# A tile's fourth mixed result one step behind its set, the last Ln and Exp ahead of the statistics, and affine parts one step sooner in the tail

## What was changed

`mixed(i)` now names the sets that `dve_mix` takes in step i: those that ended in step i - 2, but the fourth set of a B tile (j = 3) those that ended in step i - 1. The count of the semaphore follows the same list. On ScalarE the statistics of the O units of step NST - 2 move from step NST - 1 to step NST, where they stand behind the last set's Ln and Exp. On VectorE the affine parts from step NST + 3 on belong to the O units of one step before, not of two.

```diff
@@ -503,6 +503,10 @@
 
         return STEPS[i] if 0 <= i < NST and STEPS[i]["last"] else None
 
+    def mixed(i):
+
+        return [st for st in (ended(i - 2), ended(i - 1)) if st and not held(st) and st["i"] == i - (1 if (st["kind"], st["j"]) == ("B", 3) else 2)]
+
     def setkey(st):
         return (st["kind"], st["j"], st["r"] if st["kind"] == "d16" else st["T"], st["H"])
 
@@ -675,8 +679,7 @@
         if i < NST:
             for t in (m_sc, m_ex, m_mk, m_pv):
                 t.add(i)
-        st = ended(i - 2)
-        if st and not held(st):
+        for st in mixed(i):
             m_mix.add(setkey(st))
             if st["kind"] != "B":
                 m_mo[mbuf(setkey(st))].add(setkey(st))
@@ -1204,7 +1207,7 @@
                 e.wait_ge(m_mix.sem, f - 1)
                 e.wait_ge(m_pv.sem, m_pv.at[i])
                 e.activation(out=MD[f % 2][:, :], in_=bankD[:, :], func=AF.Identity, bias=esink[:, st["j"]:st["j"] + 1]).then_inc(m_ao.sem, 1)
-            for u in units(i - 1):
+            for u in (() if i == NST - 1 else units(i - 2) + units(i - 1) if i == NST else units(i - 1)):
                 if u[0] == "O" and u[3] % 2:
                     s = ostat[obuf[u]][0:rows(u)]
                     z = xr[obuf[u]][0:rows(u)]
@@ -1519,13 +1522,12 @@
                 dve_unit(e, u)
             if i + 2 < NST:
                 dve_mask(e, STEPS[i + 2])
-            st = ended(i - 2)
-            if st and not held(st):
+            for st in mixed(i):
                 dve_mix(e, st)
             st = ended(i)
             if st:
                 dve_final(e, st)
-            for u in units(i - 2):
+            for u in (units(i - 2) if i < NST + 3 else units(i - 1)):
                 if u[0] == "O" and u[3] % 2:
                     s, z = ostat[obuf[u]][0:rows(u)], xr[obuf[u]][0:rows(u)]
                     if u == OUTB[0]:
```

## The program it belongs to

```python
# mixer A: 8 heads, windows (128,1), (512,4), (2048,16), merged by their denominators
# mixer B: 8 query and 2 KV heads, window 128, one learned sink for each head
ob = num / (den + exp(sink - m))                    # num = sum of p * v, den = sum of p
mix = concat([oa * silu(ga), ob * silu(gb)], -1)
out = einsum('bse,ed->bsd', mix, w_o)
z = ALPHA * x + out
y = (z - mean(z)) * rsqrt(var(z) + 1e-5) * ln_g + ln_b
```

## Where the time went without the edit

| quantity | value |
|---|---|
| time, median of 3 runs | 993.29 us (991.59 to 1002.72) |
| profiled execution, its own time | 993.37 us |
| span of the slowest core in it (core 5) | 991.8 us |
| spans of all cores | 976.2 to 991.8 us |
| mean granted TensorE clock, core 5 | 0.929 of full speed |
| PE busy | 822.2 us (83%) |
| DVE busy | 625.3 us (63%) |
| ACT busy | 610.7 us (62%) |
| output projection matmuls L927, 512 of them | 125.7 us busy, 29.0 us idle before them, of which 18.2 us before DVE's L1506 |
| 865 to 900 us: PE busy, DVE busy, ACT busy, clock | 23.41, 27.30, 17.54 us of 35, 0.80 |
| 900 to 935 us | 29.48, 26.73, 23.13 us of 35, 0.90 |
| 960 to 992 us | 15.45, 21.80, 9.81 us of 32, 0.77 |

### Profiler output for the unedited kernel

The page is one execution under the profiler, slowest core; times in us unless marked ns, Lnnn a source line. Parts: engine busy times, 40 slices in busy tenths (PEclk is TensorE's granted clock), DMA queues, the critical chain, the costliest instruction groups (busy, mean ns, idle before and its releaser), DMA issues.

```text
span 991.8 us, 25236 instructions; the slowest of 8 cores (976.2 to 991.8 us)
## 1 busy us (share of the span) xinstructions
PE 822.2 (83%) x8860; PEld 478.0 (48%) x8860; DVE 625.3 (63%) x1282; ACT 610.7 (62%) x993; POOL 51.8 (5%) x80
## 2 busy tenths in 40 slices
PE   2896999669989789798798899999898887869864
PEld 1663656435646447466374464544453433424322
DVE  0232465565875777677656465567666787787686
ACT  1463568547767666576767777867766446556652
POOL 2000000102000110010000000000000000000000
PEclk9998999979999989799799999999999789979888
DMA  9998264667784786765453415617342656642443
GB/s 159 181 192 186 70 130 77 108 133 128 163 167 86 142 138 133 171 124 123 96 144 99 104 53 102 221 62 217 98 145 96 176 114 154 132 153 81 136 153 126
DMA packets 137431, 130.81 MB, mean 132 GB/s; under 512 B 61036, under 2 KB 117756, under 8 KB 135388
## 3 DMA queue, kind: packets, MB, share of 16 engines
q1 hardware_dynamic: 106396, 104.12, 37.8%
q0 software_dynamic: 30912, 25.07, 19.3%
HBM read 115.61 MB, written 37.83 MB: 155 GB/s over the span
## 4 chain that ended last, share of the span: by engine, by line
PE 52%; DMA 14%; DVE 11%; issue 11%; ACT 8%; SPq 2%; DVEq 0%; ACTq 0%; POOL 0%; POOLq 0%
PE ps L920 18%; PE ps L932 11%; PE ps L927 8%; PE scores L956 5%; PE ps L990 4%; DMA arena<-c_ktab 4%; DMA xT_sb<-xT 3%; DMA arena<-ca 3%; PE ps L1004 3%; DMA t_v<-arena 2%; ACT arena L1140 2%; DVE arena L1534 2%; SPq L1739 1%; DVE arena L1447 1%; PE ps L813 1%
## 5 line engine op out<-in xcount | busy, mean ns | idle before, releaser
L920 PE MATMUL ps<-xT_sb,arena 128*128 128x512 bf16 x1024 | 263.2, 406 | 39.3 <-DMA xT_sb<-xT 18.2
L1140 ACT ACTIVATE arena<-scores 128x1024 bf16<-128x1024 f32 (+1 forms) x236 | 237.5, 1016 | 44.1 <-PE scores L956 43.2
L1447 DVE TENSOR_TENSOR arena<-arena 128x1024 bf16<-128x1024 bf16 (+1 forms) x236 | 159.6, 682 | 69.6 <-ACT arena L1140 68.4
L920 PEld LDWEIGHTS ps<-xT_sb,arena 128*128 128x128 bf16 x1024 | 97.6, 102 | 163.6 <-issue 75.8
L932 PE MATMUL ps<-arena,xT_sb 128*128 128x128 bf16 x2560 | 159.3, 222 | 8.1 <-DMA arena<-wA 3.2
L932 PEld LDWEIGHTS ps<-arena,xT_sb 128*128 128x128 bf16 x2560 | 147.7, 99 | 18.8 <-issue 16.3
L927 PE MATMUL ps<-arena 128*128 128x512 bf16 x512 | 125.7, 398 | 29.0 <-DVE arena L1506 18.2
L990 PE MATMUL ps<-arena 128*64 128x128 bf16 (+1 forms) x1616 | 102.3, 244 | 20.1 <-DVE arena L1447 10.5
L956 PE MATMUL scores<-arena 64*128 64x128 bf16 (+1 forms) x1616 | 109.9, 253 | 8.5 <-ACT arena L1140 6.2
L1129 ACT COPY arena<-ps 128x512 f32<-128x512 f32 x64 | 37.6, 587 | 127.4 <-PE ps L920 124.8
L1004 PE MATMUL ps<-arena 128*64 128x256 bf16 (+2 forms) x904 | 96.4, 290 | 7.4 <-DVE arena L1464 2.8
(11 more groups left out here) (153 smaller groups left out, 840.4 us busy)
## 6 DMA issues: line engine op xcount, KB each, us to landing
arena<-ca SPq DMA_DIRECT2D x48, 256.0 KB, 5.6
arena<-x SPq DMA_DIRECT2D x21, 512.0 KB, 5.5
y<-arena SPq DMA_DIRECT2D x21, 512.0 KB, 3.2
arena<-c_CS SPq DMA_DIRECT2D x16, 512.0 KB, 8.4
xT_sb<-xT POOLq DMA_DIRECT2D x8, 1024.0 KB, 14.6
pkva<-arena SPq DMA_DIRECT2D x32, 256.0 KB, 4.3
arena<-t_v SPq DMA_DIRECT2D x15, 512.0 KB, 5.8
arena<-ca POOLq DMA_DIRECT2D x48, 128.0 KB, 6.2
```

What stands on the lines that cost most here:

```text
L920: mm = e.matmul(bank[:, :], lhsT=w[:, kc, c:c + 128], rhs=rhs, start=(kc == 0), stop=(kc == 7))
L1140: e.activation(out=pT[i % 3][:, :, lo:], in_=scores[i % 2][:, :, lo:], func=AF.Exp, scale=0.125).then_inc(m_ex.sem, 1)
L1447: e.tensor_tensor(out=p, in0=p, in1=m, op=ALU.mult).then_inc(m_mk.sem, 1)
```

## Timing with the edit

Run time went down by 1.0%.

The changed kernel takes 985.17 us (median of 7 runs), the kernel before, timed beside it, 993.29 us. The ratio is 0.9898, 95% interval 0.9865 to 0.9932: 8.1 us less by the medians, about 10 by the ratio, with an interval of 7 to 13. The ratio leaves out one of the seven executions of the changed kernel, of 1033.28 us, in which the cores of one die ran at a lower clock.

What follows compares the result with a forecast made beforehand. The prediction took TensorE and VectorE to limit the B stage in turns. Its terms, 3.9 + 4 + 2.0 + 1 = 10.9 us, less 3.6 us given back, left 7.3 us: 986 us, between 979 and 993.

Steps and rivals of the forecast that it cites:

- The wait at the inner tile ends goes: B tile ends: TensorE idles for the fourth set's mix, 18.2 us in four places; mixing one step sooner shortens this.
- The 4 us allowed for these two places together: The two inner tile ends besides the one priced: sooner mixes allowed 4 us together.
- 3.9 us at tile 5: Inner tile end with 5.56 us idle: mix near 882.0, matmuls near 882.9, so 3.9 us less.
- A third given back: B stage: VectorE, nearly as busy as TensorE, waits for Exp within the step; 3.6 us of 10.9 given back.
- 2.0 us for the last mix: Tail: Ln and Exp first, mix ahead of an affine pair; projection starts near 961.7 instead of 963.73, 2.0 us.
- 1 us for the affine parts beyond the shift: Last tile: affine parts a step sooner, one 2.6 us pair leaves the queue's end; 1 us counted beyond the shift.
- The strongest counter-case: Seven tile ends: waiting for Ln and Exp stops VectorE 2 to 3 us each; 1004 us; slower by over 1%: 0.06.

## Looking back

### Why the prediction was right

The prediction said 986 us (979 to 993), 7.3 us less than before: 3.9 us at one inner tile end, 4 us at two others, 2.0 us and 1 us in the tail, less a third of the sum given back. Measured were 985.17 us, and 6.9 us in the part of the kernel that the change touches. The wait was read rightly, and the tail's terms came out; the term of the inner place that the prediction priced singly, tile 5's, was wrong and was hidden by the allowance for giving back. That the total fits so closely is in that part luck.

**The main cause.** The first output projection of a tile waited for a mix whose operands had long been ready, because VectorE takes its work in program order and the mix stood behind other work: 18.2 us of TensorE's idle time before, 7.7 after. The change gains because these mixes come sooner. That it is this, and not TensorE's clock alone, the tail shows. With the tail's parts alone sooner, the last two stages (from tile 6's projection to the last affine part) took 58.1 to 58.4 us on six cores with 13.7 to 14.0 us of it at the lower clock; before, seven cores took 61.2 to 61.3 us with 13.4 to 13.5. So there 3 us come from the order itself, at the same clock. For the whole stage the share of the clock is known less well. With TensorE's idle stretches merely filled, so that its time at the lower clock fell from 45.4 to 27.3 us but no mix came sooner, the stage gained 2.2 us on the mean of the cores; with the change it gained 6.9 at 28.8 us of lower clock. That speaks for about a third, but one core of the filled kernel, with 15.9 us at the lower clock, took 361.3 us, about 4 less than the four quickest cores before (365.0 to 365.3). The two ways to gain do not simply add up.

**Step by step.**

- *The wait at the inner tile ends goes (right in kind).* At tile 3 the idle time of 2.67 us went entirely, and its projection starts 2.8 us sooner on all eight cores (51.5 to 48.7 us between the starts of tiles 2 and 3). Three kernels with the sooner inner mixes, tile 5 among them, reached tile 4's projection on the mean 2.0 us sooner than three without (212.0 and 214.0 us into the B stage), and tile 6's 2.9 us sooner (301.9, 302.7 and 303.0 us against 305.7, 305.5 and 305.1). So 2.0 of the 2.9 us are there by tile 4. Tile 6's end shows by itself where tile 5 keeps the old step: from tile 5's projection to tile 6's 36.0 us instead of 39.2, while the filled kernel, with less time at the lower clock there (2.5 us against 5.7), took 38.8. The 4 us allowed for these two places together were about right.
- *3.9 us at tile 5 (the step that failed).* The start came 4.3 us sooner (3.9 on the core that was priced), as computed, but with tile 5 alone put back to the old step the next tile's projection began 0.6 us sooner than in the changed kernel, and the time was 983.94 us. The term was worth nothing. VectorE was busy without a gap from 877.8 to 888.8 us there, with four affine operations of 1.28 us, two of the sample's attention items, a mask, a final (a set's sum times its gate, and the denominator) and an eviction of a finished product, so the sooner start only moved TensorE's idle time behind it: 2.21 us for a final, 1.32 and 0.63 us for evictions. The mix itself now waits 0.55 us for the Exp, and a projection behind the new gaps ran at the lower clock, 3.09 us instead of 1.89.
- *A third given back (right as a sum, not as a mechanism).* Of 10.9 us counted 6.9 were measured, so 4.0 were given back, but not evenly: about 0.8 of 2.8 us at tile 3, and all of it at tile 5. Nor did it come by VectorE's wait for the Exp: at tile 5 that was 0.55 us, and the rest was work that VectorE had to do anyway.
- *2.0 us for the last mix (right).* With the tail's parts alone the last tile's projection started 2.0 us sooner. Ln and Exp ahead of the statistics are 0.79 us of that start, but of the end 0.4 us where the clock is the same, and 0.8 us on the mean of the cores.
- *1 us for the affine parts beyond the shift (right).* In the tail's parts together the stretch behind the last projection's start fell by 1.1 us; two older affine pairs stand in it now, before one. Without the sooner mix the affine parts brought 1.6 us.
- *The strongest counter-case (VectorE held 2 to 3 us at each of seven tile ends).* It did not come: the mix waited in three places, 0.55, 0.55 and, in the tail, 1.55 us, on every core. At the other tile ends the Exp was done before VectorE got there.

**What was not counted: the parts help each other.** Inner ends alone brought 1.9 us and the tail alone 3.3, together 5.2 of 6.9. With the inner ends alone the last two stretches took 1.1 us more than before. About half of that came before the last tile's projection, at less time at the lower clock (2.4 us against 7.0), with TensorE's idle stretch there unchanged at 6.93 us. The other half came behind it, as the clock came back 3.6 to 5.1 us after the projection's start instead of 3.0. In the whole change that idle stretch is 4.78 us, and the last two stretches take 58.4 us as with the tail alone. The remaining 0.6 us are within what the means are good to.

Of the clock, the rows show: after an idle stretch of 5.56 us eight matmuls of 512 columns took 3.57 us, at full clock 1.89. The Trainium skill's page "TensorE: Matmul & The Clock Gate", section "HAM oscillation — how this bites in real kernels", says that a matmul stream with waits in it falls back to the lower clock again and again; this trace agrees, with 45.4 us of such time in the B stage. Its advice to keep TensorE busy was worth 2.2 us here on the mean of the cores, and about 4 on one.

The Trainium skill's page "VectorE: DVE Perf Modes", section "The TRN2 errata — SBUF-src ops pay a fixed extra latency per instruction", gives a float32 tensor_tensor add of 512 elements 691 ns; the sample's multiply of that size (L1410), which reads and writes SBUF, takes 673 to 686 ns in this case's trace, which agrees within 3%.

### What to carry to other kernels

Where an engine works in program order, ask of each result that another engine waits for: when were its operands ready, and what stood ahead of it? In this kernel moving it up paid where less stood in VectorE's queue behind it (tile 3, the tail), and nothing where everything behind waited for VectorE anyway (tile 5); so look at the 10 us behind the wait before pricing the wait. Read a change of a few microseconds stage by stage on all cores: one core's timeline put the inner gain at 5.6 us, eight cores put it at 3 to 4, and the whole spans could not resolve it.

### What the runs showed of the hardware

- Cores that ran the same instructions took 55.6 or 58.4 us for the same stage, in steps that follow the time at the lower clock (10.2 or 17.0 us). Other kernels that are the same up to there show both values too, on other cores.
- With 4 us of idle time less at tile 5 the clock still dropped, at another place: between the starts of tiles 5 and 6 the cores of the changed kernel spent 3.4 to 10.2 us at the lower level, and one row of eight matmuls, 1.89 us on every core before, took 1.89 us on two of them and 2.91 to 3.57 on the others.
- Filling four idle stretches with 44 matmuls lowered the lower-clock time by 18.1 us and shortened the stage by 2.2 us on the mean of the cores. On the one core whose clock stayed at its upper level from tile 5's projection to the end of the last one, the 64 matmuls of the last took 13.97 us instead of 15.66 (as on another core), and the stage 361.3 us.
